# Prompt recurrences of a hybrid decoder: one solve level fewer, rows spread by transfers, scaling on GpSimd

**Profiler page.** How to read it: one execution, slowest core, us unless ns; L and a number is a source line. 1 busy time by engine, 2 the same in 40 slices (tenths; PEclk the granted TensorE clock), 3 DMA queues, 4 the chain that set the end, 5 groups by cost and what they waited for, 6 DMA issues and landing times. The chain is left out here.

```text
span 4206.1 us, 55492 instructions
## 1 busy us (share of the span) xinstructions
PE 3761.1 (89%) x22164; PEld 3196.9 (76%) x22164; DVE 1934.0 (46%) x3806; ACT 1272.7 (30%) x2881; POOL 414.2 (10%) x287
## 2 busy tenths in 40 slices
PE   5999698697979999999979996877889899999998
PEld 4888587445658999997768885764465689999875
DVE  3234577663435333335542336776634443333345
ACT  2111255452223212124331113554422221221333
POOL 0035101001201000000000550000021000000000
PEclk9999799788989999999989997997989899999999
DMA  7344321304523222245543433213063422222553
GB/s 243 122 143 148 112 64 61 103 7 173 201 86 108 61 76 71 65 158 199 194 159 108 152 139 90 65 60 98 8 250 121 142 81 61 76 69 68 217 182 134
DMA packets 297372, 491.67 MB, mean 117 GB/s; under 512 B 65925, under 2 KB 225317, under 8 KB 292528
## 3 DMA queue, kind: packets, MB, share of 16 engines
q1 hardware_dynamic: 291851, 412.88, 30.3%
q0 software_dynamic: 4608, 67.11, 3.9%
q10 hardware_dynamic: 656, 8.13, 0.6%
HBM read 386.90 MB, written 116.45 MB: 120 GB/s over the span
## 5 line engine op out<-in xcount | busy, mean ns | idle before, releaser
L1041 PE MATMUL ps<-h_hi,fu_hi 128*128 128x344 f32 x2112 | 681.7, 323 | 11.5 <-DVE h_lo L1265 7.3
L1043 PE MATMUL ps<-h_hi,fu_lo 128*128 128x344 f32 x2112 | 677.2, 321 | 0.0
L1042 PE MATMUL ps<-h_lo,fu_hi 128*128 128x344 f32 x2112 | 676.8, 320 | 0.0
L564 PE MATMUL ps<-zi_whi,h_hi 128*128 128x468 f32 (+1 forms) x1152 | 433.0, 376 | 50.0 <-DVE zi_wlo L645 50.0
L1041 PEld LDWEIGHTS ps<-h_hi,fu_hi 128*128 128x128 f32 x2112 | 397.6, 188 | 15.5 <-DVE h_lo L1265 7.8
L1043 PEld LDWEIGHTS ps<-h_hi,fu_lo 128*128 128x128 f32 x2112 | 398.4, 189 | 0.0
L1042 PEld LDWEIGHTS ps<-h_lo,fu_hi 128*128 128x128 f32 x2112 | 397.7, 188 | 0.0
L568 PE MATMUL ps<-zi_wlo,h_hi 128*128 128x468 f32 (+1 forms) x1024 | 384.0, 375 | 0.0
L569 PE MATMUL ps<-zi_whi,h_lo 128*128 128x468 f32 (+1 forms) x1024 | 383.7, 375 | 0.0
L1067 PE MATMUL ps<-fd_whi,fd_fhi 128*128 128x512 f32 x704 | 278.4, 395 | 14.9 <-DVE fd_flo L1282 14.2
L564 PEld LDWEIGHTS ps<-zi_whi,h_hi 128*128 128x128 f32 x1152 | 217.3, 189 | 79.8 <-DVE h_lo L641 51.3
(11 more groups left out here) (633 smaller groups left out, 6951.8 us busy)
## 6 DMA issues: line engine op xcount, KB each, us to landing
w_ahead<-w_ffn_down SPq DMA_DIRECT2D x44, 1024.0 KB, 6.0
z<-zi_z SPq DMA_DIRECT2D x112, 234.0 KB
zi_h<-z SPq DMA_DIRECT2D x64, 384.0 KB, 4.6
f_all<-fu_f SPq DMA_DIRECT2D x44, 516.0 KB, 3.4
w_ahead<-w_ffn_gate SPq DMA_DIRECT2D x44, 512.0 KB, 4.8
w_ahead<-w_ffn_up SPq DMA_DIRECT2D x44, 512.0 KB, 6.0
fd_raw<-w_ffn_down SPq DMA_DIRECT2D x22, 1024.0 KB, 5.5
zi_raw<-w_in SPq DMA_DIRECT2D x24, 936.0 KB, 5.3
```

The source lines that it names most:

```text
L564: nc.tensor.matmul(out, rows_hi, w_hi[:, i % 2, k, c0], start=(k == 0), stop=False)
L1041: nc.tensor.matmul(out, up_hi[f % 2][:, j, k, :], h_hi[:, k, seg], start=(k == 0), stop=False)
L1042: nc.tensor.matmul(out, up_hi[f % 2][:, j, k, :], h_lo[:, k, seg], start=False, stop=False)
L1043: m = nc.tensor.matmul(out, up_lo[f % 2][:, j, k, :], h_hi[:, k, seg], start=False, stop=(k == KD - 1))
```

**Timings so far.**

| | before |
|---|---|
| time, median of 3 | 4198.66 us |
| profiled execution's own time | 4208.24 us |
| its span | 4206.1 us |
| TensorE matmul, busy | 3761.1 us (89%) |
| TensorE weight load, busy | 3196.9 us (76%) |
| VectorE, busy | 1934.0 us (46%) |
| ScalarE, busy | 1272.7 us (30%) |
| GpSimd, busy | 414.2 us (10%) |

**Reference program.**

```python
def step(S, inp):
    qc, kc, vc, gc, bc = inp
    G = jnp.cumsum(gc, axis=1)
    Gh = jnp.moveaxis(G, 2, 1)
    decay = jnp.exp(jnp.where(incl, Gh[..., :, None] - Gh[..., None, :], -jnp.inf))
    kk = jnp.einsum('bthd,bshd->bhts', kc, kc)
    bh = jnp.moveaxis(bc, 2, 1)
    tmat = jnp.where(strict, bh[..., :, None] * kk * decay, 0.0) + eye
    rhs_v = jnp.moveaxis(vc * bc[..., None], 2, 1)
    rhs_k = jnp.moveaxis(kc * (bc * jnp.exp(G))[..., None], 2, 1)
    u = lax.linalg.triangular_solve(tmat, rhs_v, left_side=True, lower=True, unit_diagonal=True)
    w = lax.linalg.triangular_solve(tmat, rhs_k, left_side=True, lower=True, unit_diagonal=True)
    delta = u - jnp.einsum('bhtd,bhde->bhte', w, S)
    qk = jnp.einsum('bthd,bshd->bhts', qc, kc) * decay
    o = (jnp.einsum('bhts,bhse->bthe', qk, delta)
         + jnp.einsum('bthd,bhde->bthe', qc * jnp.exp(G)[..., None], S))
    ...
```

**Patch.**

- The gate beta goes into the exponent of the column factor, as its logarithm, so that the scaled copies of keys and values and the transposes of the keys disappear.
- The doubling stops after five levels, at inverses of the 64x64 halves. The last step is done on the right-hand side: solve the upper half, subtract its product, solve the lower half.
- The rows are stored to memory once and loaded for each tile, broadcast to all partitions.
- The norm scaling and the gating of the outputs go from ScalarE and VectorE to GpSimd.
- The mLSTM output of a tile and its state update go into the next loop turn, and the order on all engines is new.

```diff
+        r_rows = nc.dram_tensor("r_rows", (2, NT, H * P), F32, kind="Internal").ap()
...
 LEV = 7
+STEPS = LEV - 2
...
+    def rows_in(t):
+        if t >= 2:
+            sp.wait_ge(S("shifted"), t - 1)
+        for k in range(2):
+            sp.dma_start(R.brow[:, t % 2, k].rearrange("p h n -> p (h n)"), env["r_rows"][k, t].partition_broadcast(P)).then_inc(S(f"rows_in{t % 2}"), 16)
...
+    for k, ready in enumerate(("decay_rows", "max_rows")):
+        sp.wait_ge(S(ready), 1)
+        sp.dma_start(env["r_rows"][k].rearrange("t (h n) -> (t h) n", h=H), R.rows[:, k]).then_inc(S("rows_stored"), 16)
+    sp.wait_ge(S("rows_stored"), 32)
+    rows_in(0)
+    rows_in(1)
...
         pool.wait_ge(S("sq_in"), p + 1)
-        G_.tensor_tensor(R.r12[:, p % 2], R.ss12[:, p % 2], mhalf[:, 0:12], ALU.pow).then_inc(S("r_all"), 1)
+        link(G_.tensor_tensor(R.r12[:, q], R.ss12[:, q], mhalf[:, 0:12], ALU.pow))
...
+        link(G_.tensor_tensor(R.y[:, q], R.o3[:, q].rearrange("p j h d -> p (j h) d"), bc(R.r12[:, q], 12, [P, 12, HD]), ALU.mult))
+        pool.wait_ge(S("gain"), p + 1)
+        y = R.y[:, q].rearrange("p a d -> p (a d)")
+        G_.tensor_tensor(y, y, R.gain[:, q].rearrange("p j n -> p (j n)"), ALU.mult).then_inc(S("y_ready"), 1)
...
+        if main:
+            products(2)
+        if post:
+            pe.wait_ge(S("rvp"), p + 1)
+            pe.wait_ge(S("xt_up"), STEPS * t)
+            for h in range(H):
+                m = T.matmul(ps[lower, 6, h * HD:h * HD + HD], R.XT[lower, qo, h, lower], R.rvp[lower, h, :], start=True, stop=True)
+            m.then_inc(S("x1_up"), 1)
+        if main:
+            updates(2)
+        if post:
+            pe.wait_ge(S("x1"), p + 1)
+            for h in range(H):
+                m = T.matmul(ps[upper, 6, h * HD:h * HD + HD], R.NLT[lower, qo, h, upper], R.dl[lower, h, :], start=True, stop=True)
+            m.then_inc(S("n_x1"), 1)
...
         if main:
-            updates(1)
+            products(3)
         if post:
-            pe.wait_ge(S("rvp"), p + 1)
-            pe.wait_ge(S("xt_up"), 6 * p + 6)
-            pe.wait_ge(S("mi"), p + 1)
+            pe.wait_ge(S("rest"), p + 1)
             for h in range(H):
-                m = T.matmul(ps[:, 6, h * HD:h * HD + HD], R.XT[:, qo, h, :], R.rvp[:, h, :], start=True, stop=True)
-            m.then_inc(S("delta"), 1)
+                m = T.matmul(ps[upper, 6, 256 + h * HD:256 + h * HD + HD], R.XT[upper, qo, h, upper], R.rvp[upper, h, :], start=True, stop=True)
+            m.then_inc(S("x2_up"), 1)
...
-        if prep:
-            pe.wait_ge(S("kb"), n + 1)
-            turn("k", n, [pair(R.kb, k) for k in range(2)])
-            pe.wait_ge(S("rows"), 1)
...
-            T.matmul(ps[:, 4, :], R.pick[:, n, :], R.mrow[:].rearrange("p h n -> p (h n)"), start=True, stop=True)
-            T.matmul(ps[:, 5, :], R.pick[:, n, :], R.grow[:].rearrange("p h n -> p (h n)"), start=True, stop=True).then_inc(S("row_sums"), 1)
...
-            products(6)
...
-        if main:
-            updates(6)
...
-            for j in range(3 * H):
-                m = A.activation(R.y[:, qo, j, :], R.o3[:, qo, j // H, j % H, :], ACT.Copy, scale=R.r12[:, qo, j:j + 1])
-            m.then_inc(S("y_scaled"), 1)
...
+    link(V.tensor_tensor(qa[:, NEGG], qa[:, LB], qa[:, GC], ALU.subtract))
+    link(V.tensor_tensor(qa[:, WE], qa[:, EGE], qa[:, NEGG], ALU.add))
...
+            link(V.scalar_tensor_tensor(R.rvp[:], R.rv[:, qo], 0.5, R.t1[:], ALU.mult, ALU.subtract), S("rvp"))
...
-        if prep:
-            link(V.tensor_tensor(R.kb[:], R.xq[:, qo, 4:8, :], heads(R.col(BETA, n)), ALU.mult), S("kb"))
...
+        if post:
+            dve.wait_ge(S("n_x1"), p + 1)
+            link(V.tensor_tensor(R.rvp[HD:P], R.rvp[HD:P], ps[HD:P, 6, 0:256].rearrange("p (h d) -> p h d", d=HD), ALU.subtract), S("rest"))
...
-            dve.wait_ge(S("row_sums"), n + 1)
-            link(V.tensor_tensor(R.w2[:], ps[:, 5, :].rearrange("p (h n) -> p h n", h=H), every(R.maskT[:]), ALU.add))
+            dve.wait_ge(S(f"rows_in{qo}"), 32 * (n // 2 + 1))
+            link(V.tensor_tensor(R.w2[:], R.brow[:, qo, 0], every(R.maskT[:]), ALU.add))
...
-            masked(6)
...
-            updated(6)
...
-            link(V.tensor_tensor(R.y[:, qo].rearrange("p a d -> p (a d)"), R.y[:, qo].rearrange("p a d -> p (a d)"),
-                                 R.gain[:, qo].rearrange("p j n -> p (j n)"), ALU.mult), S("y_ready"))
```

More of the change, by code:

```diff
@@ L1451, in __init__ @@
         self.scan = ctx.enter_context(nc_t("r_scan", [32, 2, 64 + P], F32))
[L1452 to L1456, removed]
+        self.rows = ctx.enter_context(nc_t("r_rows", [32, 2, P], F32))
+        self.brow = sb("brow", 2, 2, H, P)
         self.ta, self.tb, self.qk = sb("ta", 8, HD), sb("tb", 8, HD), sb("qk", 2, 8, HD)
         self.sqj = sb("sqj", 12, HD)
-        self.kb, self.kzg, self.kzm, self.rv = sb("kb", H, HD), sb("kzg", 2, H, HD), sb("kzm", 2, H, HD), sb("rv", 2, H, HD)
-        self.TM, self.TR, self.TG, self.KBT = sb("TM", 2, 4, P), sb("TR", 2, 4, P), sb("TG", 2, 4, P), sb("KBT", 2, 2, P)
+        self.kzg, self.kzm, self.rv = sb("kzg", 2, H, HD), sb("kzm", 2, H, HD), sb("rv", 2, H, HD)
+        self.TM, self.TR, self.TG = sb("TM", 2, 4, P), sb("TR", 2, 4, P), sb("TG", 2, 4, P)
         self.wm, self.w2 = sb("wm", H, P), sb("w2", H, P)
@@ L1510, in values_in @@
             sp.wait_ge(S("gain"), t - 1)
+            sp.wait_ge(S("rvp"), t - 1)
         else:
@@ L1541, in prompt_sync @@
             heads_in(t + 2)
+            rows_in(t + 2)
         if 1 <= t and t + 1 < NT:
@@ L1628, in products @@
             else:
-                pe.wait_ge(S("x_up"), 6 * t + s - 1)
+                pe.wait_ge(S("x_up"), STEPS * t + s - 1)
+                if STEPS * t + s > 2:
+                    pe.wait_ge(S("xt_up"), STEPS * t + s - 2)
                 turn_x(t)
@@ L1635, in updates @@
         def updates(s):
-            pe.wait_ge(S("y_in"), 6 * t + s)
-            if 6 * t + s > 1:
-                pe.wait_ge(S("xt_up"), 6 * t + s - 1)
+            pe.wait_ge(S("y_in"), STEPS * t + s)
+            if s > 1:
+                pe.wait_ge(S("xt_up"), STEPS * t + s - 1)
             for h in range(H):
@@ L1643, in prompt_tensor @@
         if post:
-            pe.wait_ge(S("x_up"), 6 * t)
+            pe.wait_ge(S("x_up"), STEPS * t)
+        if main:
+            products(1)
+        if post:
             turn_x(p)
-        if post:
             pe.wait_ge(S("m_state"), p + 1)
@@ L1650, in prompt_tensor @@
             for k in range(2):
-                m = T.matmul(ps[:, 7, k * P:k * P + P], R.KBT[:, qo, k, :], R.Sgdn[:, k, :], start=True, stop=True)
+                m = T.matmul(ps[:, 7, k * P:k * P + P], R.TG[:, qo, 2 + k, :], R.Sgdn[:, k, :], start=True, stop=True)
             m.then_inc(S("k_state"), 1)
+        if main:
+            updates(1)
+        if post:
             pe.wait_ge(S("om"), p + 1)
@@ L1656, in prompt_tensor @@
             m.then_inc(S("g_inter"), 1)
-        if main:
-            products(1)
         if prep:
             pe.wait_ge(S(f"heads_in{qo}"), 48 * (n // 2 + 1))
+            turn("g", n, [pair(R.xq[:, qo], k) for k in range(4)])
+        if main:
+            products(2)
[5 more added lines that the diff above has]
+            m.then_inc(S("x1_up"), 1)
+        if main:
+            updates(2)
+        if post:
+            pe.wait_ge(S("x1"), p + 1)
+            for h in range(H):
+                m = T.matmul(ps[upper, 6, h * HD:h * HD + HD], R.NLT[lower, qo, h, upper], R.dl[lower, h, :], start=True, stop=True)
+            m.then_inc(S("n_x1"), 1)
+        if prep:
             turn("m", n, [R.zq[:, qo, 2 + i // 2, (i % 2) * P:(i % 2) * P + P] for i in range(4)])
         if main:
-            updates(1)
+            products(3)
         if post:
-            pe.wait_ge(S("rvp"), p + 1)
-            pe.wait_ge(S("xt_up"), 6 * p + 6)
-            pe.wait_ge(S("mi"), p + 1)
+            pe.wait_ge(S("rest"), p + 1)
             for h in range(H):
-                m = T.matmul(ps[:, 6, h * HD:h * HD + HD], R.XT[:, qo, h, :], R.rvp[:, h, :], start=True, stop=True)
-            m.then_inc(S("delta"), 1)
-        if main:
-            products(2)
-        if prep:
-            turn("g", n, [pair(R.xq[:, qo], k) for k in range(4)])
-        if main:
-            updates(2)
+                m = T.matmul(ps[upper, 6, 256 + h * HD:256 + h * HD + HD], R.XT[upper, qo, h, upper], R.rvp[upper, h, :], start=True, stop=True)
+            m.then_inc(S("x2_up"), 1)
+        if prep:
+            pe.wait_ge(S("roped"), n + 1)
+            turn("r", n, [pair(R.qk[:, qo], k) for k in range(4)])
+        if main:
+            updates(3)
         if post:
@@ L1685, in prompt_tensor @@
         if main:
-            products(3)
+            products(4)
         if prep:
[L1688 to L1691, removed]
-        if prep:
-            pe.wait_ge(S("kb"), n + 1)
```

(176 more changed lines are left out.)

103 lines of the change are left out of this document (25 added, 78 removed).

**Effect.** Run time went down by 1.2%.

The kernel takes 4146.46 us after the change (median of 4 runs, 4143.36 to 4149.69), against 4198.72 us before (also 4 runs): ratio 0.9881, 95% interval 0.9869 to 0.9892, 1.2% faster. The profiled execution has a span of 4141.6 us, against 4206.1 us.

A forecast was written before the change was run, and what follows sets the result against it. TensorE was taken as close to the limit in the prompt recurrences; 4198.7 us less 58 us (16 tiles at 3.6 us) plus 8 us for setup gave about 4149 us, 4115 to 4182 us 8 times in 10.

The forecast's parts named there:

- The rows' matmuls: Prompt recurrences, each tile: spreading the rows by matmul leaves TensorE, taking 1.9 us of work away.
- The sixth level: Solve in each recurrence tile: one of six levels, a turn and two products, leaves TensorE, 2.2 us less.
- GpSimd idles 28.65 us per tile, so the scaling and gating fit there and cost nothing: Recurrence tiles: output scaling and gating move into GpSimd's idle 28.65 us per tile, at no cost.
- 16 tiles at the steady price, nothing lost at the ends: Both layers' recurrences, eight tiles each: 3.6 us saved on every one of 16 tiles, 58 us.
- The rows' trip through memory: Setup before each layer's first tile: two serial transfers add about 4 us per layer, 8 us in all.
- The other side: Half solve: three unhidden hand-overs cost 4.2 us per tile against 3.6 gained, giving 4217 us; unlikely, slower by over 0.5%: 0.04.

**Why the prediction was right, and where it was not.**

The forecast was 4149 us, the measured time 4146.46 us. The main cause is the one that it named: the prompt recurrences are limited by TensorE, and the change takes 4.2 us of TensorE's work from each tile (busy time per tile 28.24 us before, 24.03 us after, at full clock in both). The tile falls from 31.15 to 27.24 us. The forecast was 2.6 to 3.8 us of work and 3.6 us per tile in all, so it was right in kind and a little low. That the sum came within 3 us is in part luck: several terms were off and nearly cancelled, and the recurrences became 41.5 us shorter where the forecast had 50 us.

- **The rows' matmuls (forecast 1.9 us per tile): right.** When matmuls of their shape were issued again, TensorE was busy for 1.92 us more per tile, the tile took 1.91 us more and the kernel 4180.6 us: work on TensorE goes into the tile one to one.
- **The sixth level (forecast 2.2 us): right, by a comparison of two runs.** With the level put back a tile took 28.26 us, 2.31 us more than the 25.95 us of a tile that is free of GpSimd's block. Compared plainly with the changed kernel it seems to cost only 1.02 us, because it also moves VectorE past GpSimd's gating.
- **"GpSimd idles 28.65 us per tile, so the scaling and gating fit there and cost nothing": the step that failed.** GpSimd had the time, but its gating pass of 1.81 us blocks an instruction of VectorE that reads two operands from SBUF: a maximum over 128 x 4 elements takes 1.46 us instead of 0.17 us and ends with the pass. It stands ahead of the first level's subtraction, so TensorE waits. Without the gating a tile took 25.95 us, 1.29 us less, and the kernel 4128.2 us. With the scaling and gating back on ScalarE and VectorE a tile took 26.20 us and the kernel 4137.1 us, beside 4147.2 us for the changed kernel. The two recurrence stages then took 558.5 us, against 576.8 us for the changed kernel. This part of the change made them slower. The Trainium skill, in "SBUF — State Buffer", section "Who interferes with whom", says that a VectorE instruction with two SBUF inputs contends with a GpSimd instruction that reads SBUF; the trace agrees for the gating pass, 1.46 us against 0.17 us. The trace before had shown the like: in the projection stage a VectorE subtraction of 128 x 464 elements took 1.96 us beside GpSimd's multiplications, where 0.65 us is the median.
- **16 tiles at the steady price, nothing lost at the ends: wrong.** Only seven turns per layer have a main tile and the next one's preparation; these 14 turns saved 58.4 us, what the forecast had put on 16 tiles. The end of each layer, in which the work of the decode samples stands on VectorE too, grew from 50.0 and 51.5 us to 63.7 and 61.9 us, 24.0 us in both. Leaving out the gating shortened it to 56.9 and 55.2 us, 13.5 us in both; with the work kept, but on ScalarE and VectorE, it was 59.1 and 59.5 us, 7.0 us less in both. So the move to GpSimd explains some 7 of the 24 us. The lower clock (0.71 there, 0.84 to 0.88 before) may be a part of the rest. With TensorE's waits filled the clock was 0.92 and the end still 64 us, but the filling matmuls also delayed TensorE's own products; with the sixth level put back the clock was 0.83 and 0.82 and the end 60 us, some 55.5 us without the two levels that stand in it, by estimate. So the cause of the rest stays open. By the trace, the last tile's mLSTM output and state now stand in the last turn, and ScalarE starts its last sums of squares 3.4 us after their input is there, since it waits inside the gates of the decode samples.
- **The rows' trip through memory (forecast 8 us given back in all): the wrong sign.** The setup became 7.1 us shorter in both layers together. The row matmuls that the transfers replace ran there at a granted clock of 0.50 (1.2 GHz): the spreading of the first tile's rows took 3.9 us in the setup against 1.9 us in the steady tile, behind TensorE's transposes, and VectorE had the rows 34.3 us after the stage's start. The transfers run beside the transposes, and VectorE had the rows after 31.7 us, though it still waited 4.15 us for them. When the matmuls were issued again on data that nobody reads, the setup stayed at 38.9 and 39.0 us (39.2 and 38.8 us without them): so it is the wait for their result that went, as far as the traces show; the rest of the 3.5 us per layer was not isolated.
- **The other side (three hand-overs of the half solve, 4.2 us per tile if none hides): did not come.** Before ScalarE's two copies of the solved halves it idles 0.90 and 0.79 us, but TensorE's waits per tile, 2.91 us before, are 1.91 us once the gating is out. So the hand-overs hide behind the levels.

The stages of the recurrences explain 41.5 us of the gain. The other 7 to 11 us of the measured medians were not attributed. Stages that the change does not touch scatter by as much: two profiled executions of the changed kernel differ by 11.9 us, their recurrences by 1.2 us. A steady gain in a later stage is not excluded.

**What to carry to other kernels.**

Where one engine is busy for nine tenths of a loop at full clock, price a change by that engine's work in one turn, and count the turns that really have the steady length; setup and end get terms of their own. An idle engine is not free work space if it shares something with an engine on the chain: look in the trace for instructions of that engine that grow while the idle one works. When a part is put back and costs less than its work, look for a collision that it moved out of the way.

**What the runs showed of the hardware.**

- GpSimd's gating pass (128 x 768, both inputs in SBUF) held up a four-column VectorE instruction with two SBUF inputs until its end, 1.46 us for 0.17 us; VectorE instructions with one input from PSUM ran beside it at their usual time (0.42 us). The scaling pass before it, of the same size, does the same where the two meet: in the end of the first layer the four-column instruction took 0.57 us and ended with that pass.
- GpSimd's power over 128 x 12 elements, 2.51 us long, held up nothing: a VectorE product with both inputs in SBUF, started 0.41 us into it, took 0.43 us, its usual time. This differs from the same page of the Trainium skill, "SBUF — State Buffer", whose section "🔬 SBUF: two separate sides" says that the pair is held for the whole instruction; the measurement decides.
- In the end of a layer, matmuls put into TensorE's waits raised the granted clock from 0.71 to 0.92 and left the stretch as long; they also stood ahead of TensorE's own products, one of which started 0.56 us after its input was there, 0.05 us without them.
